# Where attention's first four q tiles are projected, where their squares lie, and when one weight slot is requested

**Trace summary.** The page is one execution under the profiler, slowest core; times in us unless marked ns, Lnnn a source line. Parts: engine busy times, 40 slices in busy tenths (PEclk is TensorE's granted clock), DMA queues, the critical chain, the costliest instruction groups (busy, mean ns, idle before and its releaser), DMA issues.

```text
span 3878.9 us, 59650 instructions; the slowest of 8 cores (3848.3 to 3878.9 us)
## 1 busy us (share of the span) xinstructions
PE 3748.1 (97%) x20480; PEld 1824.9 (47%) x20480; DVE 1599.3 (41%) x2374; ACT 1621.8 (42%) x2827; POOL 1016.2 (26%) x918
## 2 busy tenths in 40 slices
PE   7999999999998999999999999999999899999999
PEld 3444444444444665444444444444444466644444
DVE  5565542233354334222355655432223633342224
ACT  4654441223237885111235544421112488831113
POOL 2454432222124300112224544311122331021111
PEclk9999998999999999999999999999999999999999
DMA  8322168533345232412472122693123443113212
GB/s 185 61 41 45 36 127 185 87 74 83 78 85 92 39 58 34 74 32 44 62 167 55 32 44 46 127 161 59 25 44 55 80 81 59 34 32 63 44 22 87
DMA packets 411426, 275.13 MB, mean 71 GB/s; under 512 B 273792, under 2 KB 370304, under 8 KB 410624
## 3 DMA queue, kind: packets, MB, share of 16 engines
q0 software_dynamic: 96032, 111.16, 18.9%
q1 hardware_dynamic: 315104, 160.17, 17.8%
HBM read 275.46 MB, written 41.94 MB: 82 GB/s over the span
## 4 chain that ended last, share of the span: by engine, by line
PE 89%; DVE 3%; issue 3%; ACT 3%; DMA 2%; SPq 0%; POOL 0%; ACTq 0%; DVEq 0%; POOLq 0%
PE psall L327 84%; PE psall L326 5%; ACT sb_M L990 1%; DMA sb_M<-yg_scr 1%; DMA sb_uT<-sb_U 1%; DVE sb_M L1092 1%; DVE sb_M L1082 0%; DVE sb_M L1081 0%; DMA sb_M<-x 0%; PE psall L393 0%; DVE sb_U L1040 0%; DMA sb_uT<-sb_G 0%; DVE sb_M L1304 0%; ACT sb_M L796 0%; SPq L1773 0%
## 5 line engine op out<-in xcount | busy, mean ns | idle before, releaser
L327 PE MATMUL psall<-sb_ring,sb_M 128*128 128x512 bf16 x5120 | 1133.7, 384 | 14.8 <-DMA sb_M<-yg_scr 14.8
L327 PE MATMUL psall<-sb_uT,sb_ring 128*128 128x512 bf16 x5120 | 1127.7, 381 | 9.0 <-ACT sb_M L767 7.3
L327 PE MATMUL psall<-sb_ring,sb_uT 128*128 128x512 bf16 x3328 | 821.5, 382 | 12.2 <-DMA sb_uT<-sb_U 5.8
L327 PEld LDWEIGHTS psall<-sb_ring,sb_M 128*128 128x128 bf16 x5120 | 506.0, 99 | 636.5 <-issue 83.9
L327 PEld LDWEIGHTS psall<-sb_uT,sb_ring 128*128 128x128 bf16 x5120 | 501.1, 98 | 616.7 <-issue 43.8
L897 ACT ACTIVATE sb_M<-psall 128x512 f32<-128x512 f32 x512 | 305.6, 598 | 1126.1 <-PE psall L327 1119.4
L1174 DVE TENSOR_TENSOR sb_M<-sb_M,psall 128x1024 f32<-128x1024 f32 x288 | 351.7, 1221 | 676.5 <-PE psall L327 676.2
L990 ACT ACTIVATE sb_M<-psall 128x1024 bf16<-128x1024 f32 x512 | 513.7, 1025 | 59.1 <-PE psall L327 40.3
L1472 POOL TENSOR_TENSOR sb_M<-sb_M 128x512 bf16<-128x512 f32 x256 | 267.2, 1044 | 1012.3 <-ACT sb_M L897 1012.3
L327 PEld LDWEIGHTS psall<-sb_ring,sb_uT 128*128 128x128 bf16 x3328 | 326.0, 98 | 409.9 <-issue 28.1
L1189 DVE TENSOR_TENSOR sb_M<-sb_M 128x512 bf16<-128x512 f32 x256 | 179.4, 701 | 655.7 <-ACT sb_M L897 655.6
(11 more groups left out here) (93 smaller groups left out, 2243.9 us busy)
## 6 DMA issues: line engine op xcount, KB each, us to landing
sb_ring<-mlp_w POOLq DMA_DIRECT2D x64, 1024.0 KB, 13.7
sb_M<-x SPq DMA_DIRECT2D x64, 512.0 KB, 5.3
sb_ring<-ret_w_in POOLq DMA_DIRECT2D x16, 1024.0 KB, 12.1
yg_scr<-sb_M SPq DMA_DIRECT2D x128, 128.0 KB, 1.7
y<-sb_M SPq DMA_DIRECT2D x32, 512.0 KB, 4.1
sb_ring<-ret_w_in POOLq DMA_DIRECT2D x16, 512.0 KB, 12.7
sb_ring<-ret_w_out POOLq DMA_DIRECT2D x8, 1024.0 KB, 8.8
sb_ring<-attn_w_in POOLq DMA_DIRECT2D x6, 1024.0 KB, 11.4
```

The source lines that it names most:

```text
L327: return e.matmul(out, w, x, start=start, stop=stop)
```

**Timings so far.**

| | before |
|---|---|
| time, median of 3 runs (lowest to highest) | 3879.86 us (3867.81 to 3975.11) |
| profiled execution, its own time | 3880.96 us |
| its span, slowest core (all cores) | 3878.9 us (3848.3 to 3878.9) |
| granted TensorE clock of the slowest core, mean | 0.986 |
| TensorE matmul busy | 3748.1 us (97%) |
| VectorE, ScalarE, GpSimd busy | 1599.3, 1621.8, 1016.2 us |
| chain that ended last, by engine | PE 89%, DVE 3%, issue 3%, ACT 3%, DMA 2% |
| L1174, VectorE, adds an output tile to X | mean 1221 ns |
| L771, ScalarE, squares a tile of X for its norm | mean 1059 ns |
| L990, ScalarE, exponential of one score step | mean 1025 ns |
| L1304, VectorE, one product of a q half with a table | two in 1.30 us in the chain |
| one load of 1024 KB from attn_w_in, issue to landing | median 11.4 us |

**Computes.**

```python
def rms_norm(x, g):
    xf = x.astype(jnp.float32)
    y = xf * lax.rsqrt(jnp.mean(xf * xf, axis=-1, keepdims=True) + RMS_EPS)
    return (y * g.astype(jnp.float32)).astype(x.dtype)
...
def attention_mixer(h, w_in, w_out, q_gain, k_gain, cos, sin):
    B, S, _ = h.shape
    proj = h @ w_in                                                      # (B,S,1536)
    ...
    q = apply_rope(rms_norm(q, q_gain), cos, sin) * (ATTN_HEAD_DIM ** -0.5)
    k = apply_rope(rms_norm(k, k_gain), cos, sin)
    ...
    def one_block(q_blk):                                                # (B,K,G,QB,d)
        s = jnp.einsum('bkgqd,bksd->bkgqs', q_blk, k).astype(jnp.float32)
        p = jax.nn.softmax(s, axis=-1).astype(v.dtype)
        return jnp.einsum('bkgqs,bksd->bkgqd', p, v)
    ...
    return o @ w_out

def sq_relu_mlp(h, w1, w2):
    return jnp.square(jax.nn.relu(h @ w1)) @ w2
...
def reference(x, ...):
    h = x
    for i in range(DEPTH):                    # 0: retention, 1: attention
        u = rms_norm(h, norm_mix[i])
        ...
            h = h + retention_mixer(u, ...)
        ...
            h = h + attention_mixer(u, ...)
        u = rms_norm(h, norm_mlp[i])
        h = h + sq_relu_mlp(u, mlp_w1[i], mlp_w2[i])
    return rms_norm(h, final_norm)
```

**Modification.**

- `Q_AFTER`: q tiles 0 to 3 are projected behind output tiles 9, 10, 11 and 12.
- `QS`: the squares of every q tile go into the region of that tile's own product `Aq[c % 2]`. They no longer use `QR`, whose waits for transposes move from the square to `q_scale` on GpSimd.
- `q_tile` takes the place of two calls of `q_products`: it waits for both squares, sums them first, and then writes the four products. `q_stat` on ScalarE runs in the same round as the squares.
- SyncE's order of tables and transposes in the last quarter is new.
- Of the two weight loads that GpSimd requested at the start of the last quarter's output tiles, one is requested behind key tiles 0 and 1, the other in attention with the three that were requested there.

```diff
--- before.py
+++ after.py
@@ -22,7 +22,7 @@
 
 STEPS = 256
 Q_FIRST = 4
-Q_AFTER = {9: 0, 11: 1, 12: 2, 13: 3}
+Q_AFTER = {9: 0, 10: 1, 11: 2, 12: 3}
 Q_LAG = {4: 3, 5: 4}
 
 
@@ -200,17 +200,13 @@
         PT = [M(R0 + (10 + 4 * i) * KB, [1024], BF16) for i in range(3)]
         ON = M(R0 + 22 * KB, [2, 4, 128], BF16)
         QR = view(Gz, 0, [2, 8, 128], BF16)
-        QS = [M(R0 + 26 * KB, [8, 128], BF16), M(R0 + 30 * KB, [8, 128], BF16)]
+        QS = [M(R0 + 8 * KB, [8, 128], BF16), M(R0 + 16 * KB, [8, 128], BF16)]
         va = M(R0 + 32 * KB, [16, 2, 130], BF16)
         Ak = [M(R0 + 41216, [2, 2, 128], F32), M(R0 + 26 * KB, [2, 2, 128], F32)]
         Bk = [M(R0 + 43264, [2, 2, 128], F32), M(R0 + 30 * KB, [2, 2, 128], F32)]
         KR = M(R0 + 45312, [2, 2, 2, 128], BF16)
         TK = view(Cz, 0, [2, 2, 128], F32)
         TQ = view(Cz, 2048, [2, 2, 128], F32)
-
-        def squares(c):
-
-            return QR[:, c % 2, :, :] if c < 6 else QS[c % 2]
 
         def ring_cols(slot):
             return view(ringz, slot * 8 * KB, [8, 512], BF16)
@@ -925,10 +921,8 @@
                                 q_square(s, Q_AFTER[c - 1], 1, 3)
                             if c >= 5 and c % 2 == 1:
                                 kv_stat(s, c - 5)
-                            if c - 2 in Q_AFTER and c - 2 < 13:
-                                q_stat(s, Q_AFTER[c - 2])
-                            if c == 14:
-                                q_stat(s, Q_AFTER[13])
+                            if c - 1 in Q_AFTER:
+                                q_stat(s, Q_AFTER[c - 1])
                             u_free(s, 1, c)
                             norm_sums(c, U[:, c % 2, :], s, 4)
                         if q == 3 and l == 1:
@@ -969,14 +963,10 @@
 
             def q_square(s, c, hf, bank):
                 e.wait_ge(p_q, 32 * s + 2 * c + hf + 1)
-                if hf == 0 and 2 <= c < 6:
-                    e.wait_ge(m_qr[c % 2], 16 * (8 * s + c // 2))
-                if hf == 0 and c == 6:
-                    e.wait_ge(g_kr, 8 * s + 8)
-                if hf == 0 and c >= 8:
-                    e.wait_ge(d_qss, 16 * s + c - 1)
+                if hf == 0 and c >= 2:
+                    e.wait_ge(g_qr, 16 * s + c - 1)
                 pq = P(bank).rearrange("p (h d) -> p h d", d=128)
-                e.activation(squares(c)[:, 4 * hf:4 * hf + 4, :], pq, AF.Square).then_inc(a_qsq, 1)
+                e.activation(QS[c % 2][:, 4 * hf:4 * hf + 4, :], pq, AF.Square).then_inc(a_qsq, 1)
 
             def q_stat(s, c):
                 e.wait_ge(d_qss, 16 * s + c + 1)
@@ -1238,8 +1228,7 @@
                             kv_products(s, c - 5)
                             kv_sums(s, c - 5)
                         if q == 3 and l == 0 and c - 1 in Q_AFTER:
-                            q_products(s, Q_AFTER[c - 1], 0, 2)
-                            q_products(s, Q_AFTER[c - 1], 1, 3)
+                            q_tile(s, Q_AFTER[c - 1], (2, 3))
                         add_tile(s, 1 + 4 * l + q, c, p_w2, 16 * (8 * s + 4 * l + q) + c + 1)
                         if s == 0 and l == 0 and q in (1, 2) and c % 4 == 3:
                             next_x_scale(8 * (q - 1) + 3 + c // 4)
@@ -1289,22 +1278,21 @@
                 n = 8 * s + c // 2
                 e.reduce_sum(kss[:, n % 2, :, :], KR[:, (c // 2) % 2, :, :, :], axis=AX.X).then_inc(d_kss, 1)
 
-            def q_products(s, c, hf, bank):
-                pq = P(bank).rearrange("p (h d) -> p h d", d=128)
-                e.wait_ge(a_qsq, 32 * s + 2 * c + hf + 1)
-                if hf == 0:
-                    e.wait_ge(m_tq[c % 2], 16 * (8 * s + c // 2 + 1))
-                    k = 16 * s + c
-                    if c > 0:
-                        e.wait_ge(g_q, k)
-                    if c > 1:
-                        e.wait_ge(g_qr, k - 1)
-                for w, dst in ((0, Aq[c % 2][:, hf, :, :]), (1, Bq[:, hf, :, :])):
-                    t = TQ[:, c % 2, w, :].unsqueeze(1).to_broadcast([128, 4, 128])
-                    ins = e.tensor_tensor(dst, pq, t, op=ALU.mult)
-                ins.then_inc(d_qab, 1)
-                if hf == 1:
-                    e.reduce_sum(qss[:, c % 2, :], squares(c), axis=AX.X).then_inc(d_qss, 1)
+            def q_tile(s, c, banks):
+
+                k = 16 * s + c
+                e.wait_ge(a_qsq, 2 * k + 2)
+                e.reduce_sum(qss[:, c % 2, :], QS[c % 2], axis=AX.X).then_inc(d_qss, 1)
+                e.wait_ge(m_tq[c % 2], 16 * (8 * s + c // 2 + 1))
+                if c > 0:
+                    e.wait_ge(g_q, k)
+                e.wait_ge(d_qss, k + 1)
+                for hf in range(2):
+                    pq = P(banks[hf]).rearrange("p (h d) -> p h d", d=128)
+                    for w, dst in ((0, Aq[c % 2][:, hf, :, :]), (1, Bq[:, hf, :, :])):
+                        t = TQ[:, c % 2, w, :].unsqueeze(1).to_broadcast([128, 4, 128])
+                        ins = e.tensor_tensor(dst, pq, t, op=ALU.mult)
+                    ins.then_inc(d_qab, 1)
 
             def head_out(s, hq):
                 n = 32 * s + hq
@@ -1330,7 +1318,8 @@
                     for i in units_at.get(n - 1, ()):
                         kind, c, hf = units[i]
                         if kind == "q":
-                            q_products(s, c, hf, bank_of_unit(i))
+                            if hf == 1:
+                                q_tile(s, c, (bank_of_unit(i - 1), bank_of_unit(i)))
                         elif kind == "k":
                             kv_tile(s, c, i)
                         else:
@@ -1497,11 +1486,12 @@
                     if l == 1 and q == 0:
                         load_weights(2)
                     if l == 0 and q == 3:
-                        load_weights(2)
                         for c in range(5, 16):
                             if c % 2 == 1:
                                 kv_rotate(s, c - 5)
                                 kv_scale(s, c - 5)
+                            if c == 5:
+                                load_weights()
                             if c - 1 in Q_AFTER:
                                 q_rotate(s, Q_AFTER[c - 1])
                                 q_scale(s, Q_AFTER[c - 1])
@@ -1537,7 +1527,7 @@
                 n = 16 * s + c
                 e.wait_ge(a_qrs, n + 1)
                 e.wait_ge(g_q, n + 1)
-                if c >= 6:
+                if c >= 2:
                     e.wait_ge(m_qr[c % 2], 16 * (8 * s + c // 2))
                 e.tensor_tensor(QR[:, c % 2, :, :].rearrange("p (a h) d -> p a h d", a=2), Aq[c % 2],
                                 qss[:, c % 2, :].rearrange("p (a h) -> p a h", a=2).unsqueeze(3).to_broadcast([128, 2, 4, 128]),
@@ -1551,7 +1541,7 @@
                     q_rotate(s, c)
                     q_scale(s, c)
                     if c == 6:
-                        load_weights(3)
+                        load_weights(4)
                 load_weights(2)
 
             load_weights()
@@ -1717,26 +1707,17 @@
                     table_q(s, 1)
                 for c in range(16):
                     if l == 0:
-                        if c == 10:
-                            transpose_u(s, 1, c)
-                            table_k(s, 8)
-                            transpose_q(s, 0)
-                            table_q(s, 2)
-                            transpose_k(s, 6)
-                        elif c == 13:
-                            transpose_q(s, 1)
-                            table_q(s, 3)
-                            transpose_u(s, 1, c)
-                            transpose_q(s, 2)
-                            table_q(s, 4)
-                        else:
-                            if c == 14:
-                                transpose_q(s, 3)
-                                table_q(s, 5)
-                            transpose_u(s, 1, c)
-                            if c >= 4 and c % 2 == 0:
-                                table_k(s, c - 2)
-                                transpose_k(s, c - 4)
+                        if c == 14:
+                            transpose_q(s, 3)
+                            table_q(s, 5)
+                        transpose_u(s, 1, c)
+                        if c >= 4 and c % 2 == 0:
+                            table_k(s, c - 2)
+                        if c in (10, 11, 12):
+                            transpose_q(s, c - 10)
+                            table_q(s, c - 8)
+                        if c >= 4 and c % 2 == 0:
+                            transpose_k(s, c - 4)
                     else:
                         if s == 0 and c < 8:
                             next_u(c + 8)
```

**After the run.** The edit cost 1.9% of the run time.

The changed kernel is slower: the ratio to the kernel before is 1.0194, 95% interval 1.0146 to 1.0242, which is about 75 us (57 to 94): 3943.81 to 3953.26 us against 3867.81 and 3879.86 us. The forecast was 3857 us, 22 us less than the 3879.86 us that it started from. Executions in which the cores of a die ran at a lower clock are left out of every ratio, all rows of after are of core 5, on the die that was not affected, and the first three rows of the table can't be compared closely, because core 5 of the kernel before ran at a granted clock of 0.87 and 0.96 between 500 and 1050 us.

What follows compares the result with a forecast made beforehand. TensorE, busy for 97% of the span, was the bound, so only its waits or low clock could be saved: 17.6 + 5.8 less about 1, some 22 us, giving 3857 us, between 3843 and 3872.

Steps and rivals of the forecast that it cites:

- the start of attention: In each sequence TensorE waits 9.3 and 9.4 us for transposed q tile 3; some 7 us of the 9.3 saved.
- the first key pair: TensorE's wait there for a transpose of U, together 5.8 us, should be removed by moving both 1 MB weight loads.
- The prediction's sum: About 8.8 us in each sequence, 17.6 + 5.8 less about 1, some 22 us saved.
- The strongest way to a slower kernel: SyncE blocks on transposes of U, tables come late, each q tile stalls TensorE 3 us or more; about 3885 us, no separate chance.
- The step that the transposed q tile 3 lands when output tile 15 ends: Start of attention, first sequence: tile projected about 3.6 us earlier, table requested sooner, transpose landing at about 1170.
- the first exponential: Start of attention: it stands behind the norm of output tile 15 on ScalarE, about 3.2 us after that tile.
- The clock: Start of attention: with the wait mostly gone, the first spare unit gives back 1.4 us and the slow scores about 0.4.
- q tile 2 waiting for q tile 1: Q tile 2, projected one output tile behind q tile 1, waits for its first products: up to 1 us lost per sequence.

**Why the prediction was wrong.**

**The main cause of the outcome, missed altogether.** The prediction said that the change acts on two places in each sequence, the start of attention and the first key pair. It acts on a third: `q_tile` also handles the spare tiles, q tiles 4 to 15, whose two halves are projected between attention's score steps into two PSUM banks in turn. There the old order gave the first half's bank back while the second half was still being multiplied. The new one sums the whole tile's squares first, because they lie where the first half's product goes, and so gives it back only after the second half, a square (0.60 us), the sum (1.22 us) and two products (1.24 us). The next tile's first half waits for that bank, and TensorE with it: 24 waits, 70.5 us in all, where there had been 4 waits, 2.8 us in all. With this part alone in the kernel before it took 2.39% more (2.18 to 2.59), 92 us; with this part alone undone in the changed kernel it took 0.31% less than before (0.18 to 0.43). With both halves waited for but the sum behind the products, the loss was 1.28% (0.77 to 1.79) and the waits 45.4 us. The prediction's sum had no term for this. The diff showed it: `if hf == 1` in attention's stream, and TensorE's wait `d_qab >= 32 * s + 2 * c + hf + 1` for the unit two before.

**The strongest way to a slower kernel.** The prediction had SyncE bring tables late and each q tile stall TensorE by 3 us or more, in the last quarter, and put that at about 3885 us. Stalls of 3 us did come, but among the spare tiles and from VectorE's order; the table of q tile 3, which had cost VectorE 8.31 us, cost 0.54. That this rival pointed the right way is luck, as its cause was not the one that acted.

**The start of attention, about 7 us of wait saved in each sequence.** Right in size: the waits fell from 9.3 and 9.4 us to 2.8 and 3.3. The step that the transposed q tile 3 lands when output tile 15 ends was 2.85 us too early, because SyncE's queue issued its transpose 2.5 us after GpSimd had finished it, behind a transpose of U. That cost little, as the forecast had said: the first exponential began 3.7 us after tile 15 (3.2 forecast).

**The clock, 1.4 us given back by the first spare unit and 0.4 by the scores.** In the first sequence the scores' four matmuls did shorten, from 1.87 to 1.06 us. In the second sequence the change brought 1.42 us instead of 1.86 for the scores and 2.46 instead of 2.87 for the unit. So the second term of this step came and the first was sized too high, 0.2 and 0.4 us instead of 1.4.

**The first key pair, 5.8 us from moving both loads.** Nothing of this came. The waits for a transpose of U are 6.2 us after the change. The moved load runs beside the transposes for the pair of key tiles 4 and 5, one of which took 8.35 us to land. The prediction looked at whether the moved load is in time for q tile 0 and not at what it runs beside. With the spare tiles put back, the kernel took 0.9974 of the time before with the old requests and 0.9969 with the new ones, the same within the intervals. The 5.8 us were also those of the slowest core; on the others of the kernel before these waits were 2.1 to 6.4 us.

**q tile 2 waiting for q tile 1, up to 1 us.** No such wait in the changed kernel, one of 0.38 us in the first sequence with the spare tiles put back.

Without the missed part the change is 12 us faster (7 to 17), not 22. In the first sequence the part from the output tiles to the first score is 7.0 us shorter (97.7 against 104.7), attention 0.7 us longer (334.1 against 333.4), and the 5.8 us are absent. In that form the kernel took 3848.78 to 3857.31 us, close to the forecast of 3857 us; that is luck, because the forecast started from 3879.86 us, while the kernel before took 3861.93 to 3866.48 us beside it.

**The matmuls' clock added to the loss.** In the stretch after some waits the granted clock falls. Stretches of the changed kernel, core 5 (stretch in us, its length; busy us and instructions of PE, of TensorE's weight loads, DVE, ACT, POOL; granted clock; DMA share; GB/s); the last is the first attention as a whole:

```profile
1224.00:1229.00 5.00, 5.00 (x34) 3.31 (x34) 0.91 (x2) 2.05 (x2) 2.48 (x2) 0.66 1.08 137
1229.00:1243.00 14.00, 10.96 (x104) 6.94 (x101) 3.56 (x10) 11.52 (x14) 1.90 (x1) 1.00 1.23 172
1243.00:1249.00 6.00, 4.92 (x47) 3.29 (x48) 2.13 (x4) 2.70 (x3) 2.49 (x2) 1.00 1.17 191
1155.00:1529.70 374.70, 332.93 (x2976) 211.42 (x2977) 124.24 (x253) 281.24 (x342) 62.32 (x49) 0.97 0.32 54
```

A wait of 2.67 us for a bank ends at 1223.86. At 0.66, a mean over parts at half (1.2 GHz) and at full clock (2.4 GHz), eight matmuls of 128x129 took 1.07 us instead of 0.62. The wait of 3.55 us that ends at 1244.08 left the clock at 1.00, so not every wait costs this. Over the first attention matmuls were busy 332.9 us instead of 324.5, which is 8.4 of its 41.3 us; no run separates the clock from the waits that go before it. The Trainium skill, "TensorE: Matmul & The Clock Gate", section "What's actually happening", says that the gated state is the default and that activity releases it; the trace agrees in part, 0.66 behind one wait and 1.00 in the next stretch, which has none for a bank, but also 1.00 around the next one.

**What to carry to other kernels.**

When one helper serves two stages, cost the change in each: here the first four q tiles could be summed first and multiplied after at no more than one wait of 0.38 us, and the tiles whose halves arrive in turn through two alternating banks could not: there it cost 92 us. Whatever delays the last reader of a bank is paid by the next matmul that writes it, and by all that stands behind that matmul on an in-order engine. Laying scratch data under a result saves space but adds an order between its readers and that result; look for what the order holds up.

**What the runs showed of the hardware.**

Requesting a 1 MB load later, 28 us instead of 2 us after the output tiles begin (1085.7 against a start at 1057.3, and 1076.0 against 1073.9), and a second one only in attention, did not remove the slow landing of a transpose of U; a later transpose was slow instead. In the kernel before, a transpose of U beside two loads took 7.63 us to land; after the change one beside a single load took 8.35 us in the first sequence and 10.10 us in the second, and one in the same chain ahead of the load took 3.06 us. That the load is what slows them is argued from this coincidence and from the wait that moved with the request; a run with no load at all in this stretch was not made.

A pause of TensorE of 2.8 us ahead of the scores and one of 0.9 us behind them left the first spare unit's eight matmuls at 3.13 us in the changed kernel and at 3.62 us with the spare tiles put back. Behind a pause of 9.34 us in the kernel before they took 3.32 us, and later ones took 1.89 us. On these rows the short pauses cost about as much clock as the long one.
